# Dilated attention in a decoder layer: masks as 0/1 products on Pool, two query blocks per step, tile order V-Q-K

## The edit

The masks become tables of 0 and 1 for four 128x128 tiles at once, built by VectorE after the first pair's projections. A step now handles two query blocks with the scores of both key blocks in one bank (two banks alternate), one Exp, then on Pool a product with the mask table (512 columns) and the sum of the two key halves (256 columns). Two steps later PV and one denominator matmul of 256 columns write one bank, from which VectorE adds two halves. Projected tiles go in the order V, Q, K for each 512 tokens; V always uses bank 0, Q and K rotate over banks 1 to 3. The V transposes are issued later in a pair.

```diff
@@ -800,12 +798,20 @@
     Kbs = [oc[0][:, 2048:6144], oc[2][:, 2048:6144]]
     VT = Dw[:, 12288:16384]
     Qs = [Dw[:, 16384 + i * 2048:16384 + (i + 1) * 2048] for i in range(2)]
-    PT4 = [Dw[:, 20480 + i * 512:20480 + (i + 1) * 512] for i in range(4)]
+    PTs = [Dw[:, 20480 + i * 512:20480 + (i + 1) * 512] for i in range(4)]
+    PSs = [Dw[:, 22528 + i * 256:22528 + (i + 1) * 256] for i in range(4)]
     sqb = [Dw[:, 11264 + i * 512:11264 + (i + 1) * 512] for i in range(2)]
     rrb = [Dw[:, 9216 + i * 1024:9216 + (i + 1) * 1024].bitcast(F32) for i in range(2)]
     tt(out=qk[:, 2:3], in0=qk[:, 0:1], in1=qk[:, 1:2], op=ALU.mult)
-    for g in range(3):
-        ts(out=masksh[:, g, :], in0=masks[:, 2 * g, :], scalar1=hm[:, 0:1], scalar2=None, op0=ALU.add)
+    MT = {key: E[:, o:o + 512] for key, o in (((2, 2), 0), ((1, 1), 512), ((1, 0), 1024), ((0, 1), 6176), ((0, 0), 6688))}
+
+    def mask_tables():
+
+        for (g, nh), m in MT.items():
+            for bi in range(2):
+                ts(out=m[:, bi * 128:(bi + 1) * 128], in0=masks[:, 2 * g, :],
+                   scalar1=(hm[:, 1:2] if bi < nh else 1.0), scalar2=None, op0=ALU.mult)
+                cp(out=m[:, (2 + bi) * 128:(3 + bi) * 128], in_=masks[:, 2 * g + 1, :])
 
     def own_dst(flat, g, tb):
         if g == 2:
@@ -833,8 +839,10 @@
     fins = []
 
     def proj(w, rhs, ncols, kind, dst, shape):
-        pb = pctr[0] % 4
-        pctr[0] += 1
+        pb = 0
+        if kind != "v":
+            pb = 1 + pctr[0] % 3
+            pctr[0] += 1
         for k in range(KC):
             mm(pss[pb][:, 0:ncols], w[:, k, :], rhs(k), k == 0, k == KC - 1)
         if kind == "v":
@@ -881,56 +889,53 @@
             return (qb // 4, True, cur) if qb % 4 == 0 else (cur - 1, False, cur)
         return (0, True, cur) if qb == 0 else (cur - 1, False, cur)
 
-    def canon(buf, g, qb4):
+    def canon(buf, g, s):
         if g == 2:
-            return buf[:, qb4 * 512:(qb4 + 1) * 512], (lambda ap: ap)
+            return buf[:, s * 256:(s + 1) * 256], (lambda ap: ap)
         if g == 1:
-            v = buf.rearrange("p (a r n q) -> p a r n q", a=4, r=4, n=4)[:, :, qb4, :, :]
-            return v, (lambda ap: ap.rearrange("p (n a q) -> p a n q", n=4, a=4))
-        v = buf.rearrange("p (n c b q) -> p n c b q", n=16, c=4, b=4)[:, :, qb4, :, :]
-        return v, (lambda ap: ap.rearrange("p (b n q) -> p n b q", b=4, n=16))
+            v = buf.rearrange("p (a r n q) -> p a r n q", a=4, r=4, n=4)[:, :, s // 2, 2 * (s % 2):2 * (s % 2) + 2, :]
+            return v, (lambda ap: ap.rearrange("p (n a q) -> p a n q", n=2, a=4))
+        v = buf.rearrange("p (n c b q) -> p n c b q", n=16, c=4, b=4)[:, :, s // 2, 2 * (s % 2):2 * (s % 2) + 2, :]
+        return v, (lambda ap: ap.rearrange("p (b n q) -> p n b q", b=2, n=16))
 
     def attend(g, h, Q, K, Vb):
         first, last = g == GS[0], g == GS[-1]
 
-        def scores(qb4, kbi):
-            pt = PT4[2 * (qb4 % 2) + kbi]
-            for bi in range(4):
-                qb = 4 * qb4 + bi
-                prev, halo, cur = keys_of(g, qb)
-                kb = prev if kbi == 0 else cur
-                mk = (masksh[:, g, :] if halo else masks[:, 2 * g, :]) if kbi == 0 else masks[:, 2 * g + 1, :]
-                o = pss[5][:, bi * 128:(bi + 1) * 128]
-                mm(o, K[:, kb * 128:(kb + 1) * 128], q_block(Q, g, qb), True, False)
-                mm(o, ident[:], mk, False, True)
-            act(out=pt, in_=pss[5][:], func=AF.Exp)
-
-        def pv(qb4):
-            for bi in range(4):
-                prev, halo, cur = keys_of(g, 4 * qb4 + bi)
-                for kbi in range(2):
-                    mm(pss[6][:, bi * 128:(bi + 1) * 128], Vb[:, prev if kbi == 0 else cur, :],
-                       PT4[2 * (qb4 % 2) + kbi][:, bi * 128:(bi + 1) * 128], kbi == 0, kbi == 1)
-            for kbi in range(2):
-                mm(pss[7][:], ones_bf[:], PT4[2 * (qb4 % 2) + kbi], kbi == 0, kbi == 1)
-            for buf, pb in ((num, 6), (den, 7)):
-                d, sh = canon(buf, g, qb4)
+        def scores(s):
+            p, pt = pss[5 + s % 2], PTs[s % 4]
+            nh = 0
+            for bi in range(2):
+                prev, halo, cur = keys_of(g, 2 * s + bi)
+                nh += halo
+                for kbi, kb in ((0, prev), (1, cur)):
+                    c = slice((2 * kbi + bi) * 128, (2 * kbi + bi + 1) * 128)
+                    mm(p[:, c], K[:, kb * 128:(kb + 1) * 128], q_block(Q, g, 2 * s + bi), True, True)
+            act(out=pt, in_=p[:], func=AF.Exp)
+            tt("pool", out=pt, in0=pt, in1=MT[g, nh], op=ALU.mult)
+            tt("pool", out=PSs[s % 4], in0=pt[:, 0:256], in1=pt[:, 256:512], op=ALU.add)
+
+        def pv(s):
+            pt = PTs[s % 4]
+            for bi in range(2):
+                prev, halo, cur = keys_of(g, 2 * s + bi)
+                for kbi, kb in ((0, prev), (1, cur)):
+                    mm(pss[7][:, bi * 128:(bi + 1) * 128], Vb[:, kb, :], pt[:, (2 * kbi + bi) * 128:(2 * kbi + bi + 1) * 128],
+                       kbi == 0, kbi == 1)
+            mm(pss[7][:, 256:512], ones_bf[:], PSs[s % 4], True, True)
+            for buf, o in ((num, 0), (den, 256)):
+                d, sh = canon(buf, g, s)
                 if first:
-                    cp(out=d, in_=sh(pss[pb][:]))
+                    cp(out=d, in_=sh(pss[7][:, o:o + 256]))
                 else:
-                    tt(out=d, in0=sh(pss[pb][:]), in1=d, op=ALU.add)
+                    tt(out=d, in0=sh(pss[7][:, o:o + 256]), in1=d, op=ALU.add)
 
         yield 5.0
-        for qb4 in range(4):
-            scores(qb4, 0)
+        for s in range(10):
+            if s >= 2:
+                pv(s - 2)
+            if s < 8:
+                scores(s)
             yield 1.6
-            scores(qb4, 1)
-            yield 1.6
-            if qb4 >= 1:
-                pv(qb4 - 1)
-                yield 1.6
-        pv(3)
-        yield 1.6
         if last:
             for tb in range(4):
                 c = slice(tb * 512, (tb + 1) * 512)
@@ -971,9 +976,11 @@
             seq += [lambda: v_turn(0, NH[g], Vb)] + [halo("k", x) for x in hg] + [rest] + [own(kind, 3) for kind in "vqk"]
             seq += [lambda: v_turn(16, 16, Vb)]
         else:
-            seq = [own("v", tb) for tb in range(4)] + [lambda: v_turn(16, 16, Vb)]
-            seq += [halo("v", x) for x in hg] + [lambda: v_turn(0, NH[g], Vb)]
-            seq += [own(kind, tb) for tb in range(4) for kind in "qk"] + [halo("k", x) for x in hg]
+            seq = []
+            for tb in range(4):
+                seq += [own("v", tb)] + ([lambda: v_turn(16, 16, Vb)] if tb == 3 else []) + [own("q", tb), own("k", tb)]
+            for n, x in enumerate(hg):
+                seq += [halo("v", x)] + ([lambda: v_turn(0, NH[g], Vb)] if n == len(hg) - 1 else []) + [halo("k", x)]
         for f in seq:
             f()
             L.tick()
@@ -982,6 +989,8 @@
         if i == 0:
             hq = h2h.rearrange("p b k (n q) -> p b k n q", n=4)
             cp(out=h2t[:], in_=hq[:, 3, :, 2:4, 127])
+        if i == 0:
+            mask_tables()
         atts.append(L.spawn("att", attend(g, h, Q, K, Vb)))
 
 
@@ -1159,8 +1168,8 @@
     where = [16 * (pos % 8) + pos // 8, 4 * (pos % 32) + pos // 32, pos]
     for g in range(3):
         k, q = where[g][:, None], where[g][None, :]
-        m[:, 2 * g, :] = np.where(k >= q, 0.0, NEG)
-        m[:, 2 * g + 1, :] = np.where(k <= q, 0.0, NEG)
+        m[:, 2 * g, :] = k >= q
+        m[:, 2 * g + 1, :] = k <= q
     return m.astype(ml_dtypes.bfloat16)
 
 
@@ -1188,7 +1197,7 @@
         xo = x[b, ch * T:(ch + 1) * T].reshape(128, NT, D)
         xh = x[b, (ch - 1) * T:ch * T].reshape(128, NT, D) if ch > 0 else np.zeros((128, NT, D), np.float32)
         hm = np.zeros((128, 2), np.float32)
-        hm[:, 0] = 0.0 if ch > 0 else NEG
+        hm[:, 0] = 1.0 if ch > 0 else 0.0
         hm[:, 1] = 1.0 if ch > 0 else 0.0
         m = dict(shared)
         m.update({"xo": np.ascontiguousarray(xo), "xh": np.ascontiguousarray(xh), "cT": col(c[b]), "hm": hm})
```

More of the change, by code:

```diff
@@ L11 @@
 ALU = mybir.AluOpType
-NEG = -30000.0
 EPS = 1e-6
@@ L314, in build_nc @@
     masks = sb("masks_s", [128, 6, 128], BF16)
-    masksh = sb("masksh_s", [128, 3, 128], BF16)
     ones_bf = sb("ones_s", [128, 128], BF16)
```

## The computation

```python
SEQ, BATCH, D_MODEL, HEAD_DIM = 8192, 2, 1024, 128
DILATED_CONFIGS = ((128, 1), (512, 4), (2048, 16))   # (window, dilation), 4 heads each

x = x + 0.5 * gt1 * swiglu(mod1(rms_norm(x)))        # D_FF = 2816
h = mod2(rms_norm(x))
q, k, v, u, b, c, g_attn, g_conv = split(h @ w_in)
q, k = rms_norm per head
for g, (window, dilation) in enumerate(DILATED_CONFIGS):
    # blocks of nw = 128 queries of one stride-gathered subsequence, keys: the block before and the own block
    rel = nw + qi[:, None] - kj[None, :]
    mask = (rel >= 0) & (rel <= nw) & (key_pos >= 0)
    s = where(mask, q @ k.T * HEAD_DIM ** -0.5, -inf)
    p = exp(s - m); denom = sum(p)
# merge of the groups by softmax denominators: sum_g(p_g @ v_g) / sum_g(denom_g), per head slot
y_attn = o @ w_attn_branch
y_conv = (b * conv3(c * u)) @ w_conv_branch
x = x + gt2 * (sigmoid(g_attn) * y_attn + sigmoid(g_conv) * y_conv) @ w_out
x = x + 0.5 * gt3 * swiglu(mod3(rms_norm(x)))
```

## Where the time went without the edit

| | before |
|---|---|
| time, median of 3 runs | 2472.86 us (2457.73 to 2803.44) |
| time of the profiled execution | 2459.73 us |
| its span, slowest core | 2458.2 us |
| TensorE busy in the span | 2293.7 us (93%) |
| VectorE / ScalarE / Pool busy | 1069.3 / 603.4 / 337.1 us |
| chain of waits: share of TensorE | 81% |
| granted TensorE clock, core means | 0.980 to 0.984 |

### One profiled run, no edit

How to read it: one execution, slowest core, us unless ns; L and a number is a source line. 1 busy time by engine, 2 the same in 40 slices (tenths; PEclk the granted TensorE clock), 3 DMA queues, 4 the chain that set the end, 5 groups by cost and what they waited for, 6 DMA issues and landing times.

```text
span 2458.2 us, 32059 instructions; the slowest of 8 cores (2446.7 to 2458.2 us)
## 1 busy us (share of the span) xinstructions
PE 2293.7 (93%) x11677; PEld 1073.3 (44%) x11908; DVE 1069.3 (44%) x1691; ACT 603.4 (25%) x1044; POOL 337.1 (14%) x420
## 2 busy tenths in 40 slices
PE   3899999987999999989899999899999979999999
PEld 1444444433444444434444544444444434434444
DVE  1354544365435444534343443555433434454443
ACT  2501111132111111346565646211122211101111
POOL 2301200244112010220000001010001231020100
PEclk8999999998999999999999999999999989999999
DMA  9933812468636451494232323931301371041302
GB/s 184 169 37 41 108 19 39 62 158 201 87 52 93 62 120 13 120 142 47 39 38 31 47 31 43 139 36 15 69 35 45 81 115 26 1 77 27 52 27 111
DMA packets 260584, 174.49 MB, mean 71 GB/s; under 512 B 172112, under 2 KB 239824, under 8 KB 258512
## 3 DMA queue, kind: packets, MB, share of 16 engines
q0 software_dynamic: 152336, 135.82, 35.1%
q1 hardware_dynamic: 108096, 36.62, 7.8%
HBM read 221.56 MB, written 20.97 MB: 99 GB/s over the span
## 4 chain that ended last, share of the span: by engine, by line
PE 81%; DMA 5%; ACT 4%; issue 4%; DVE 3%; POOL 2%; SPq 0%; another core or an unknown queue 0%; ACTq 0%; DVEq 0%; POOLq 0%
PE ps L215 81%; ACT Dw L215 3%; DMA A<-xo 2%; DMA A<-w_ada 2%; DVE A L215 2%; POOL C L215 1%; ACT C L215 1%; DMA B<-B 1%; DMA A<-Dw 1%; DVE Dw L215 0%; DMA x1s<-A 0%; SPq L215 0%; POOL rstd L215 0%; DVE E L215 0%; ACT A L215 0%
## 5 line engine op out<-in xcount | busy, mean ns | idle before, releaser
L215 PE MATMUL ps<-B,Dw 128*128 128x512 bf16 x6001 | 1373.9, 384 | 53.3 <-ACT E L215 21.1
L215 PEld LDWEIGHTS ps<-B,Dw 128*128 128x128 bf16 x6144 | 601.4, 99 | 771.3 <-issue 87.1
L215 DVE TENSOR_TENSOR A<-ps,A 128x512 f32<-128x512 f32 (+1 forms) x704 | 471.2, 687 | 131.6 <-PE ps L215 125.2
L215 DVE TENSOR_TENSOR E<-ps,E 128x512 bf16<-128x512 f32 (+1 forms) x288 | 198.9, 691 | 722.2 <-PE ps L215 677.6
L215 ACT ACTIVATE E<-ps 128x512 f32<-128x512 f32 x296 | 176.2, 596 | 1282.7 <-PE ps L215 1260.1
L215 PE MATMUL ps<-Dw,E 128*128 128x512 bf16 x2003 | 464.0, 380 | 19.5 <-DVE Dw L215 8.7
L215 PEld LDWEIGHTS ps<-Dw,E 128*128 128x128 bf16 x2048 | 195.7, 98 | 272.8 <-issue 50.3
L215 ACT ACTIVATE Dw<-ps 128x512 bf16<-128x512 f32 (+1 forms) x280 | 162.8, 588 | 380.2 <-PE ps L215 370.8
L215 POOL DMA_DIRECT2D Dw<-w_in x60 | 52.6, 883 | 591.8 <-PE ps L215 591.6
L215 PE MATMUL ps<-B,C 128*128 128x512 bf16 x503 | 120.3, 379 | 0.5
L215 POOL DMA_DIRECT2D Dw<-ffn_w_gate x70 | 51.4, 735 | 437.3 <-PE ps L215 437.3
(11 more groups left out here) (88 smaller groups left out, 1047.9 us busy)
## 6 DMA issues: line engine op xcount, KB each, us to landing
Dw<-ffn_w_down POOLq DMA_DIRECT2D x66, 256.0 KB, 9.7
Dw<-w_in POOLq DMA_DIRECT2D x60, 256.0 KB, 6.1
Dw<-ffn_w_gate POOLq DMA_DIRECT2D x56, 256.0 KB, 8.6
Dw<-ffn_w_up POOLq DMA_DIRECT2D x56, 256.0 KB, 10.6
C<-w_ada POOLq DMA_DIRECT2D x24, 512.0 KB, 8.4
A<-xo POOLq DMA_DIRECT2D x4, 2048.0 KB, 11.1
x1s<-A POOLq DMA_DIRECT2D x4, 2048.0 KB, 8.8
A<-x1s POOLq DMA_DIRECT2D x4, 2048.0 KB, 9.3
```

The costliest lines, as they stand in the source:

```text
L215: ins = getattr(engine, name)(*a, **kw)
```

## Forecast, written ahead of the run

TensorE was taken to bound the attention stage; 31 us of matmuls plus 22 us of waits less 8 us of new waits gave 45 us off about 2463 us: predicted 2418 us, range 2392 to 2458.

## Measured

The edit saved 0.9% of the run time.

| | before | after |
|---|---|---|
| time, median of 20 runs each | 2468.02 us | 2441.18 us |
| ratio, 95% interval | | 0.991 [0.9887, 0.9934] |
| time of the profiled execution | 2459.73 us | 2438.19 us |
| its span, slowest core | 2458.2 us | 2436.7 us |
| TensorE busy | 2293.7 us | 2270.3 us |

The kernel became faster by 0.9%, some 22 us. The forecast was 45 us. The ratio is that of the undisturbed runs on both sides, which is why it isn't the quotient of the medians.

A forecast was written before the change was run, and what follows sets the result against it.

The forecast's parts named there:

- Off the path: VectorE's adds in the attention stage: 192 halves at maybe 0.4 us each, 15 us more in all, not charged to the time.
- Removed matmuls, 31 us: TensorE in the attention stage: 384 mask matmuls gone, 21 us, and denominator matmuls of 256 columns instead of 512, 10 us.
- Waits taken back by the tile order, 22 us: TensorE's waits for ScalarE and VectorE: spreading ScalarE's load with V in between, and two score banks, recover about 22 of 37 us.
- Pool, 8 us: Pool's product and add per attention step: 1.7 us plus handing over, fitting with little slack; 8 us of new waits charged.

## Afterwards

### Why the prediction was wrong

The prediction said: the mask and denominator matmuls leave 31 us of TensorE time, the order of tiles gives back 22 of 37 us of waits, VectorE's additional work is off the path, Pool costs 8 us; 45 us in sum. Measured were some 22 us, a ratio of 0.991 [0.9887, 0.9934].

The main cause of the measured outcome: TensorE got less work, as forecast, but the new attention made it wait for a bank. PV and denominator of every step use one bank, which VectorE empties late, and that costs 30 us; another 9 us go since V has a single bank. The attention stage goes through 12 pairs of dilation group and head; all but the first (pairs 1 to 11) took 440.6 us instead of 470.7: TensorE was busy 42 us less, but idle 54.5 us instead of 41.8. With PV and denominator alternating between two banks and the scores in one bank instead of two, nothing else changed, these pairs took 410.2 us with 25.4 us idle, and the kernel was 2.0% faster than before (1.3 to 2.8%). With V rotating over four banks the second half of the first pair took 15.2 us instead of 24.5.

- "Off the path", said of VectorE's adds: this is the step that failed. Their size was right (two halves of 0.42 us instead of one of 0.68, 14 us more in all) and VectorE is idle half of the time. But a step now comes with every tile, about 2.3 us apart, where PV came every third tile before; it has one bank instead of two; and the adds stand in VectorE's queue behind a normalization that waits for ScalarE. In one step of the timeline it took 2.9 us from the last matmul on the bank to the end of the second add, more than the 2.3 us that there were. Between 1110 and 1500 us 28 of some 84 steps waited about 1.1 us each.
- The single bank of V, put at nothing without a reason: in the first pair four V halo tiles follow each other, since that pair keeps an order of its own. 9 us, with the matmuls at the lower clock in part.
- Removed matmuls, 31 us: right in size. TensorE's busy time in pairs 1 to 11 fell by 42 us. It also spent 8.5 us instead of 34.1 at 1.2 GHz, where matmuls take about twice as long (eight took 3.57 us instead of 1.89); half of that difference is 13 us, and 29 are left for the matmuls (an estimate from these figures).
- Waits taken back by the tile order, 22 us: the total was near, in part by luck. Order and banks by kind alone, with the old attention, made pairs 1 to 11 23.3 us shorter. But the waits gave back only some 16 us (idle time 41.8 to 26.3). Less crowding on ScalarE, and a second bank for the scores, were the stated reasons. This kernel had no second bank for them. The waits for ScalarE did fall, from 22 to 13 us on one core between 1110 and 1500 us; those for VectorE, not expected to, fell as much, from 10 to 1.4. The rest is the clock, which the prediction did not name: 17 us at 1.2 GHz instead of 34.
- Pool, 8 us: its speed was nearly right (1.82 us a pair of product and sum against 1.7), and its cost was too high. Without the product the pairs took 440.2 us, as with it; with PV a step later, in two banks, some 3 us less, which the spread of the cores hardly clears. The 17 us of waits that the profile gives to Pool were waits for the bank: a Pool instruction of a later step ended at the same moment. That is read from one step of the timeline; for all of them it is shown by their going, all 17 us, when the bank was doubled and Pool's work was left as it was.

Added up: 45 forecast, less 30 for the bank of PV, 9 for that of V and 6 that the order did not give back, plus 13 for the clock and 8 for Pool that were not paid, is 21 us. The two stretches together became 21 us shorter. The measured median, 2441 us, lies in the stated range of 2392 to 2458 us, but this owes something to luck, since the 13 us of the clock were not forecast at all. The terms come from different runs and need not add up; with the tile order in place, the new attention alone was worth 6.8 us in pairs 1 to 11.

For the speed of Pool the Trainium skill ("GPSIMD Engine Reference", section "3.1 Elementwise — side-by-side cycle accounting") gives 4497 ns for a two-input add of 2048 fp32 elements, 2.2 ns an element. The trace agrees nearly: 1151 ns for 512 bf16 elements is 2.2 ns an element. No run here has an fp32 product on Pool, so what the type does is not shown. The Trainium skill ("Perfetto Trace Analysis", section "Optimizing Tensor Performance", on matmuls) advises that independent matmul groups rotate through different PSUM banks, so that evacuating one overlaps the next group's matmuls. The runs agree, with 30 us for PV and 9 us for V.

### What to carry to other kernels

A finer step in a software pipeline shortens the time in which its bank must be emptied: compare the distance of two writers of one bank with the time until the reader's turn in its own in-order queue, not with the reader's duration or its busy share. When a change deals out banks anew, ask for each bank which producer follows itself most closely, also in prologues with an order of their own. And when the profile gives a wait to an engine, look whether the instruction that ended there is one that the waiting instruction needs; if it belongs to a later step, look for another releaser.

### What was unexpected about the hardware

- The clock fell to 1.2 GHz seven times, for 27 us in all, between 1110 and 1520 us of core 3 in the kernel before, for example after three tiles in which TensorE waited 0.9 us of 3.0 each and then 2.65 us. With the whole change it fell there once, though the total of waits was larger from 1110 to 1500 us (43 us against 32, in pieces of at most 1.4 us against up to 2.6). Neither the total nor the longest piece explains it alone: with PV in two banks the waits of that core were 18 us, again in pieces of at most 1.4 us, and the clock fell between 1112 and 1480 us on seven of eight cores, where with the whole change it fell on none. On core 3 it did so right after waits of 0.42 and 1.37 us, twice. What makes it fall was not isolated.
- A VectorE add of half the size takes 416 ns instead of 682 ns: halving the operand takes off 39% of the time, not half.
